# First three pieces of each new halo chunk, run operand by operand together, in a hybrid attention and pooling layer

## What was changed

`trios` holds the piece numbers at which TensorE takes three pieces at once: one weight block of each piece for operand kc, then operand kc + 1, and so on. Kind a has two such places before and after. The kinds with a halo had none; now they have one at the first piece of every halo chunk from chunk 1 on: 16, 32 and 48 for kind b, 16, 32, 48 and 64 for kind c. Those three pieces are values of heads 0, 1 and 2.

```diff
@@ Plan.__init__
-        self.trios = () if kd.nh else (7, 14)
+        self.trios = tuple(16 * c for c in range(1, kd.nh)) if kd.nh else (7, 14)
```

## The program it belongs to

```python
h = rms_norm(x, norm_gain)
proj = jnp.einsum('bsd,de->bse', h, w_in)                 # (B, S, 16384)
q, k, v, z_attn, u_pool, z_pool, gates = jnp.split(proj, splits, axis=-1)
q = rms_norm(q.reshape(shp), q_norm_gain)                 # per head of 128
k = rms_norm(k.reshape(shp), k_norm_gain)
for g, (window, dilation) in enumerate(((128, 1), (512, 4), (2048, 16))):
    o_g, lse_g = dilated_window_attention(partial_rope(q[:, :, g]), partial_rope(k[:, :, g]), v[:, :, g], window, dilation)
# softmax-weighted mix of the three groups, gated by silu(z_attn), projected to y_attn;
# trailing means of u_pool, mapped, gated by silu(z_pool), projected to y_pool
merged = sigmoid(gates)[attn] * y_attn + sigmoid(gates)[pool] * y_pool
return x + jnp.einsum('bsd,de->bse', merged, w_out)
```

## Baseline

| | us |
|---|---|
| timed, median of 3 | 1493.43 (1479.7 to 1498.28) |
| the profiled execution | 1480.78 |
| its span, slowest core (core 3, kind c) | 1479.1 |
| cores 2, 6, 7 (kind c) | 1478.0, 1477.9, 1476.2 |
| cores 1, 5 (kind b) | 1470.7, 1469.7 |
| cores 0, 4 (kind a) | 1467.1, 1465.7 |
| core 3: TensorE busy | 1422.0 (96%) |
| core 3: VectorE, ScalarE busy | 717.9 (49%), 513.5 (35%) |

### Its profile

One profiled execution on the slowest core, in us unless ns is written; L12 is line 12 of the kernel. 1 busy time (PEld: TensorE's weight loads), 2 busy tenths in 40 slices (PEclk: granted clock), 3 DMA queues, 4 the chain that ended last, 5 costly groups with the idle time before them and its releaser, 6 DMA issues.

```text
span 1479.1 us, 23962 instructions; the slowest of 8 cores (1465.7 to 1479.1 us)
## 1 busy us (share of the span) xinstructions
PE 1422.0 (96%) x7966; PEld 736.8 (50%) x7966; DVE 717.9 (49%) x1153; ACT 513.5 (35%) x922; POOL 94.4 (6%) x182
## 2 busy tenths in 40 slices
PE   5988998999999999999999999999999999999996
PEld 3347643445555555555555555544444444444443
DVE  4245555645676667575666766575222222222211
ACT  4245545544444544444444445422111111111000
POOL 2000000000000000000000000000000000000000
PEclk9989999999999999999999999999999999999998
DMA  8972445875646553837456454454544455444983
GB/s 193 194 193 85 136 139 135 185 101 100 108 68 105 79 108 63 122 66 114 70 83 116 68 101 83 80 86 80 103 80 80 84 86 86 80 79 85 212 217 97
DMA packets 103194, 160.85 MB, mean 109 GB/s; under 512 B 53456, under 2 KB 71888, under 8 KB 102992
## 3 DMA queue, kind: packets, MB, share of 16 engines
q0 software_dynamic: 25488, 92.81, 38.5%
q1 hardware_dynamic: 65904, 57.86, 16.0%
q10 hardware_dynamic: 11664, 8.46, 1.8%
HBM read 223.98 MB, written 16.12 MB: 162 GB/s over the span
## 4 chain that ended last, share of the span: by engine, by line
PE 87%; DMA 5%; DVE 3%; ACT 3%; issue 1%; SPq 1%; POOL 0%; ACTq 0%; DVEq 0%; POOLq 0%
PE ps L921 81%; DVE s_acc L1200 2%; DMA s_cxt<-xc 2%; ACT s_sqf L990 2%; PE ps L803 2%; DMA s_cw<-wst 2%; PE ps L819 2%; PE ps L838 1%; DMA s_xs<-xc 1%; PE ps L786 0%; ACT s_csq L1015 0%; SPq L1860 0%; ACT s_crr L1027 0%; SPq L1616 0%; PE ps L848 0%
## 5 line engine op out<-in xcount | busy, mean ns | idle before, releaser
L921 PE MATMUL ps<-s_chO,s_wf 128*128 128x480 bf16 (+1 forms) x2048 | 432.0, 363 | 0.1
L921 PE MATMUL ps<-s_chO,s_cw 128*128 128x480 bf16 (+1 forms) x2048 | 432.0, 363 | 0.0
L921 PEld LDWEIGHTS ps<-s_chO,s_wf 128*128 128x128 bf16 x2048 | 197.3, 98 | 190.9 <-issue 1.0
L921 PEld LDWEIGHTS ps<-s_chO,s_cw 128*128 128x128 bf16 x2048 | 197.1, 98 | 190.8 <-issue 1.0
L1478 DVE SCALAR_TENSOR_TENSOR s_ctg<-s_ctg,ps 128x480 f32<-128x480 f32 (+1 forms) x64 | 41.3, 646 | 237.9 <-PE ps L921 236.5
L1027 ACT ACTIVATE s_crr<-ps 128x480 f32<-128x480 f32 (+4 forms) x152 | 81.5, 537 | 194.3 <-PE ps L803 180.8
L921 PE MATMUL ps<-s_chT,s_cw 128*128 128x256 bf16 (+1 forms) x768 | 132.9, 332 | 0.0
L1147 ACT ACTIVATE s_ctg<-ps,s_halfb 128x480 f32<-128x480 f32 x64 | 41.9, 654 | 258.5 <-PE ps L921 258.5
L1015 ACT ACTIVATE s_csq<-ps 128x480 bf16<-128x480 f32 (+4 forms) x152 | 81.3, 535 | 71.2 <-PE ps L921 65.0
L921 PEld LDWEIGHTS ps<-s_chT,s_cw 128*128 128x128 bf16 x768 | 76.5, 100 | 53.4 <-issue 4.5
L1582 POOL DMA_DIRECT2D s_wf<-wst x80 | 42.2, 528 | 772.8 <-PE ps L921 743.6
(11 more groups left out here) (122 smaller groups left out, 1382.1 us busy)
## 6 DMA issues: line engine op xcount, KB each, us to landing
s_cw<-wst POOLq DMA_DIRECT2D x92, 512.0 KB, 6.5
s_wf<-wst POOLq DMA_DIRECT2D x80, 512.0 KB, 6.6
s_xs<-xc SPq DMA_DIRECT2D x24, 512.0 KB, 8.9
s_cxt<-xc SPq DMA_DIRECT2D x16, 256.0 KB, 8.4
s_ck<-k2d SPq DMA_DIRECT2D x8, 512.0 KB, 9.2
s_xs<-xc SPq DMA_DIRECT2D x8, 480.0 KB, 7.6
s_cxr<-xc SPq DMA_DIRECT2D x16, 240.0 KB, 5.0
out<-s_cob SPq DMA_DIRECT2D x16, 240.0 KB, 4.9
```

The source lines that it names most:

```text
L921: ins = t.matmul(ps[p.bank][:, 0:n], lhsT=lhs, rhs=rhs, start=kc == 0, stop=kc == steps - 1)
```

## Timing with the edit

Change in run time: +0.96%.

| | before | after |
|---|---|---|
| median of 21 runs, us | 1498.15 | 1506.6 |
| ratio after to before | | 1.0096, 95% interval 1.0059 to 1.0134 |
| profiled execution, us | 1480.78 | 1510.42 |
| spans of cores 2, 3, 6, 7 (kind c) | 1478.0, 1479.1, 1477.9, 1476.2 | 1508.9, 1507.4, 1504.7, 1504.5 |
| spans of cores 1, 5 (kind b) | 1470.7, 1469.7 | 1475.1, 1473.9 |

The kernel is slower by about 8 us by the medians, 0.6% to 1.3%, within the 2% to which the prediction gave 0.96, but just above its range of 1482 to 1506 us. One thing is needed to read these numbers: the runs of both kernels fall on two levels, near 1480 and 1498 us before and near 1490 and 1506 us after, and the profiled execution of before lies on the lower one, that of after on the upper. So the 30 us between the two profiled executions are not the effect of the change; the experiments compare like with like.

The account below looks back on a forecast made before the run. TensorE was taken to bound the first 280 us of the halo cores, broken by short waits. From a profiled 1480.8 us and a timed median of 1493.4, 5 us more at piece 48 gave 1494 us, range 1482 to 1506.

Parts of the forecast that it names:

- There was no wait to remove: Core 3's projections wait only for weights, 4.2 us in all; no wait names the freshly scaled chunk.
- The group at 48 delays the squares by 5 us: On core 3 the head sum comes after 30 matmuls, not 10; next square at about 177.5 instead of 172.21 us.
- The cost of the wait is its length: TensorE's wait at piece 53 grows from 2.37 to about 7.5 us; only the 5 us are added to the time.
- Nothing happens at 16, 32 and 64: At pieces 16 and 64 no squares are near; at 32 squares already lag the pieces, so little changes.
- The larger loss that the prediction named: All four groups delay ScalarE by two whole pieces, adding 3.7 + 3.7 + 7.2 + 7.2 us: 1515 us; chance of slower 0.03.
- The base: Whole kernel before the change: profiled execution 1480.8 us, timed median 1493.4; with 5 us more, 1494 expected.
- The bound from the cores without a halo: Core 0 takes 1467.1 us unchanged, so over 2% faster is hardly possible; chance of faster 0.01.

## Review

### Why the prediction was wrong

The change makes the kernel slower by 8 us, and the main cause, the largest single one, is the group of three at piece 48: by it ScalarE runs the squares of chunk 4, the last halo chunk of kind c, 5 us later, and TensorE waits 7.1 instead of 2.4 us for their sum and restarts at half clock. On one chip the cores of kind c, which set the end, took 1479.5 us before, 1487.7 with the change and 1482.8 with the group at 48 alone taken out: 4.9 +- 0.8 of 8.2 us hang on that group. By the slowest core alone it is 4.0 of 8.9 us, so the three other groups together cost about as much.

The prediction said 1494 us, range 1482 to 1506; the measured median is 1506.6, against 1498.15 before. Two terms of its sum failed: the time of the kernel before, from which it started 9 us too low, and the groups at 16, 32 and 64, which it put at nothing and which cost 3.2 us (4.9 by the slowest core). The price of a wait on the clock was missing as well.

**There was no wait to remove: right.** The prediction read from the waits that no projection waited for freshly scaled operands. With the change the projections still wait for weights (4.4 us on core 3, 4.2 before; 0.3 more for the operands of the first chunk, which the change does not touch), and no stretch between two sums became shorter by more than 0.2 us.

**The group at 48 delays the squares by 5 us: right.** It put the next square at 177.5 us and the wait at 7.5; the trace of after has 177.44 and 7.11. That 177.44 fits so closely is partly luck, as piece 48 began 0.5 us later in that execution: counted from the piece the delay was 4.75 us, where 5.3 was forecast. That such a delay is enough to cost the time, without any change to the order of the matmuls, is shown by the kernel without any group whose chunk 4 is squared one piece later: its wait grew to 5.87 us, and it lost 4.5 us. Nothing later gave the time back, as forecast: from chunk 6's sum to the end it is 1207.1 us before and 1207.2 after.

**The cost of the wait is its length: this step failed.** The prediction took 5 us for the group at 48 and nothing for what follows the wait. After 7.1 us without work the granted clock stood at 0.50 or 0.51 of full over the 6 us from the start of the sum, the level of 1.2 GHz; after the 5.9 us of the late squares at 0.59 to 0.65, and after the 2.4 us of the kernel before at 0.72 on three of four cores (1.00 on the fourth). With the change the next stretch, up to chunk 5's sum, took 46.8 instead of 45.1 us. With 110 matmuls put into the wait the clock stayed at 1.00 and that stretch took 43.9 us; the whole kernel became no clearly faster by it (1.5 +- 0.8 us in the spans of kind c, nothing in the ratio). So the restart is shown in the stretch, 1.7 us more than before, and is too small to be told apart in the total: there the group at 48 came out at 4.9 +- 0.8 us, which is the 5 us of the prediction, since the wait grew a little less than forecast and the restart came on top. The Trainium skill, "TensorE: Matmul & The Clock Gate", section "What's actually happening", says that an idle array falls to 1.2 GHz and that activity brings 2.4 GHz back; the trace agrees, with 0.50 of full behind the 7.1 us wait and 1.00 where matmuls filled it.

**Nothing happens at 16, 32 and 64: this step failed.** The prediction looked only for squares close to the group. With those three groups alone kind c still lost 3.2 +- 0.6 us, and the slowest core 4.9 us. At 16 the later handling of the three pieces carries on to chunk 2's squares, which start 20.8 instead of 19.4 us behind the start of chunk 1's sum (core 2), and TensorE waits 0.7 to 0.9 us for a sum that it did not wait for before. At 64 the path goes through another engine: the head sum of a key comes late, VectorE stands 3.88 us at that key, the scaling behind it frees the load buffers late, the loads of chunk 6 spread over 15.0 instead of 10.3 us, and on half of the cores of kind c, those on which the loads took longest to land, the wait for chunk 6's sum grew from 1.65 us to as much as 3.44. At 32 the wait for chunk 3's sum grew from 4.2 to 5.0 us, but the stretch to it stayed at 29.5 us in one execution of the changed kernel, where head sums that had waited 0.54 and 0.41 us before (core 6) no longer did; in the two other kernels with that group it was 30.4 and 30.6 us. How the 3.2 us split over the three groups was not measured by runs of each alone, so these paths are read from the traces and not shown by taking each away. The larger loss that the prediction named, all four groups costing two whole pieces each, 21.8 us, did not come: they cost 8.2.

**The base: this step failed too, and by the most.** The forecast of 1494 with 5 us added means a base near 1489, between one profiled execution of 1480.8 and a median of three of 1493.4; the prediction gives no working for it. Over 21 runs the median of the kernel before is 1498.15. Of the 12.6 us between 1494 and 1506.6, 9.2 are the base and 3.4 the size of the change. With the measured base and the 8.2 us the sum is 1506.4; with that base and the predicted 5 us it would have been 1503, inside the range.

The bound from the cores without a halo held: kind a took 1469.1 us before and 1469.6 after. Kind b grew by 2.4 us to 1475.7 and does not set the end.

### What to carry to other kernels

Before grouping pieces to share an operand, look whether the trace names that operand as what ends a wait. Here it did not, and nothing came back; the group moved its results to its end, and the engines that work in the same order stood still until then (ScalarE 5.55 us, VectorE 3.88 us). Follow such a delay through every in-order queue to the buffers that it frees and the loads that wait for those, and not only to the next consumer. A wait that grows on TensorE is to be priced with its restart, for which the rows of a short and a long wait of the same kernel give the size. And a forecast of a few microseconds needs a base from as many runs as the result will have: here the base was off by more than the change was worth.

### What the runs showed of the hardware

There is a third granted clock beside 1.2 and 2.4 GHz. In the profiled execution of after, core 6, by stretches (columns as above: from and to, length, TensorE busy and instructions, granted clock, DMA share, GB/s):

```profile
152.00:156.00 4.00, 4.00 (x39) 1.00 0.91 189
156.00:196.00 40.00, 38.84 (x201) 0.81 0.35 105
200.00:204.00 4.00, 4.00 (x8) 0.50 0.10 33
208.00:316.00 108.00, 104.84 (x396) 0.81 0.59 143
320.00:360.00 40.00, 38.63 (x215) 1.00 0.55 106
```

The clock fell to 0.81 some 10 us after TensorE restarted at 146.29 us behind a wait of 5.03 us, and stayed there for about 160 us but for the next wait; 16 matmuls of 512 columns took 4.38 us, against 3.62 at full clock. Cores 6 and 7 fell at the same time, cores 2 and 3 at about 205 us, some 10 us behind the restart at piece 53; cores 0, 1, 4 and 5 of the same dies stood at 1.00 from 240 to 320 us, with a mean of 0.984 to 0.992 over the span. Over all runs of the kernel after the lower mean clock, 0.968 to 0.973, always came to such a pair (0 and 1, 2 and 3, 4 and 5, or 6 and 7) together. Where one pair of kind c had it and the other not, it ended 14 to 23 us later. Each run of the kernel after near 1506 us has such a pair, none near 1490; that the kernel before goes from 1480 to 1498 us by the same cause is likely but not shown, since the clocks of those runs are not on record. The Trainium skill, "TensorE: Matmul & The Clock Gate", section "Seeing it yourself", describes a current limiter that takes a whole die to 13/16 of the clock, 0.8125, once three of its cores run dense matmuls. The level agrees with 0.81; that the whole die falls does not, since here two of four cores did. No run here shows whether a longer wait makes the fall more frequent.
